# Softmax attention of a two-layer encoder step: value products with the values stationary, in the array's column halves, and a transposition of their results

**Profiler page.** One profiled execution on the slowest core, in us unless ns is written; L12 is line 12 of the kernel. 1 busy time (PEld: TensorE's weight loads), 2 busy tenths in 40 slices (PEclk: granted clock), 3 DMA queues, 4 the chain that ended last, 5 costly groups with the idle time before them and its releaser, 6 DMA issues.

```text
span 2092.8 us, 38977 instructions
## 1 busy us (share of the span) xinstructions
PE 2058.7 (98%) x16360; PEld 2007.5 (96%) x16360; DVE 1394.1 (67%) x2017; ACT 984.1 (47%) x1536; POOL 140.2 (7%) x170
## 2 busy tenths in 40 slices
PE   8999999999999999999999999999999999999996
PEld 8999999999889999999999999999988899999996
DVE  7777577545547867668786766864545587685775
ACT  7445254332554635435563543532435565362551
POOL 1001000001110000000000000000020100000001
PEclk9999999999999999999999999999999999999998
DMA  6556463222214556646354653522231246464632
GB/s 200 142 143 169 134 162 99 91 72 95 85 63 122 149 160 169 169 124 159 110 149 125 174 158 112 151 81 85 80 128 63 86 119 160 131 165 118 166 99 72
DMA packets 98623, 263.54 MB, mean 126 GB/s; under 512 B 16273, under 2 KB 16321, under 8 KB 98449
## 3 DMA queue, kind: packets, MB, share of 16 engines
q1 hardware_dynamic: 74608, 200.13, 29.1%
q0 software_dynamic: 23840, 60.92, 14.8%
HBM read 253.71 MB, written 11.44 MB: 127 GB/s over the span
## 4 chain that ended last, share of the span: by engine, by line
PE 92%; DVE 4%; ACT 2%; issue 1%; DMA 0%; DVEq 0%; SPq 0%; ACTq 0%
PE pu L690 30%; PE pu L799 20%; PE px L799 20%; PE px L690 14%; PE px L976 2%; PE px L943 1%; PE px L954 1%; DVE S L1510 1%; PE px L719 1%; PE px L754 1%; PE px L914 0%; PE px L848 0%; DVE wl L1540 0%; DVE wl L1531 0%; PE px L885 0%
## 5 line engine op out<-in xcount | busy, mean ns | idle before, releaser
L1082 ACT ACTIVATE wh<-raw 128x1024 fp32r<-128x1024 f32 (+1 forms) x116 | 118.0, 1017 | 343.2 <-PE pu L690 227.8
L690 PE MATMUL pu<-zh,wh 128*128 128x272 f32 x1056 | 231.3, 300 | 2.5 <-DVE wl L1499 1.5
L690 PE MATMUL pu<-zh,wl 128*128 128x272 f32 x1056 | 218.0, 288 | 0.0
L690 PE MATMUL pu<-zl,wh 128*128 128x272 f32 x1056 | 218.0, 288 | 0.0
L1499 DVE TENSOR_TENSOR wl<-raw,wh 128x1024 fp32r<-128x1024 f32 (+2 forms) x140 | 163.1, 1165 | 48.2 <-ACT wh L1082 39.0
L690 PEld LDWEIGHTS pu<-zh,wh 128*128 128x128 f32 x1056 | 163.9, 188 | 23.3 <-issue 16.6
L690 PEld LDWEIGHTS pu<-zl,wh 128*128 128x128 f32 x1056 | 165.9, 188 | 0.0
L690 PEld LDWEIGHTS pu<-zh,wl 128*128 128x128 f32 x1056 | 165.3, 189 | 0.0
L588 POOL DMA_DIRECT2D raw_y<-in_gate_up x86 | 75.0, 872 | 1303.1 <-DMA raw_y<-in_gate_up 1303.1
L1531 DVE TENSOR_TENSOR wl<-raw,wh 128x1024 fp32r<-128x1024 f32 x86 | 105.2, 1224 | 59.8 <-ACT wh L1112 59.5
L1112 ACT ACTIVATE wh<-raw 128x1024 fp32r<-128x1024 f32 x86 | 91.1, 1060 | 109.8 <-PE px L799 37.6
(11 more groups left out here) (323 smaller groups left out, 6463.9 us busy)
## 6 DMA issues: line engine op xcount, KB each, us to landing
raw<-in_gate_up SPq DMA_DIRECT2D x88, 512.0 KB, 4.0
raw_y<-in_gate_up SPq DMA_DIRECT2D x88, 512.0 KB, 3.9
raw_y<-in_gate_up POOLq DMA_DIRECT2D x86, 512.0 KB, 5.5
raw<-in_down SPq DMA_DIRECT2D x64, 512.0 KB, 3.6
raw<-in_w_in SPq DMA_DIRECT2D x50, 512.0 KB, 3.4
raw_q<-in_gate_up SPq DMA_DIRECT2D x86, 256.0 KB, 4.1
raw<-in_down SPq DMA_DIRECT2D x32, 384.0 KB, 3.6
raw<-in_w_out SPq DMA_DIRECT2D x16, 512.0 KB, 3.5
```

The costliest lines, as they stand in the source:

```text
L690: mm = pe.matmul(out[:, a, 0:HALF], w[slot][:, k * P:(k + 1) * P], z[:, k, a * HALF:(a + 1) * HALF], start=(first and n == 0), stop=(last ...
L1082: act.activation(unit_hi[slot][0:rows, 0:columns], raw_of(("unit", U))[0:rows, 0:columns], ACT.Copy)\
```

**Starting point.**

| what | value |
|---|---|
| device time, median of 3 runs | 2096.35 us (2096.33 to 2097.89) |
| the profiled execution: span | 2092.8 us |
| TensorE matmul busy | 2058.7 us (98%), 16360 instructions |
| TensorE weight load busy | 2007.5 us (96%) |
| VectorE busy | 1394.1 us (67%) |
| ScalarE busy | 984.1 us (47%) |
| chain that ended last | PE 92%, DVE 4%, ACT 2%, issue 1% |
| of it, value products (L976) | 2.1% |
| of it, scores (L943) and transpositions of the exponentials (L954) | 1.4% and 1.1% |
| matmul instructions at L976, both layers | 352 (bv) + 64 (cv) = 416 |
| stretch 529 to 636 us (steps of layer 0): busy | PE 106.16, DVE 57.37, ACT 61.84 us of 107.00; clock 1.00 |

**Reference program.**

```python
def attend(q, k, v, bias, valid):
    s = jnp.einsum('bihd,bjhd->bhij', q, k).astype(jnp.float32) * (q.shape[-1] ** -0.5)
    s = s + bias[None].astype(jnp.float32)
    if valid is not None:
        s = jnp.where(valid, s, -1e30)
    p = jax.nn.softmax(s, axis=-1).astype(v.dtype)
    return jnp.einsum('bhij,bjhd->bihd', p, v)
```

**Patch.** For each pair, the value product takes the values (128 keys x 64) as the stationary operand and the transposed exponentials (128 keys x rows) as the moving one; the two heads write to partitions 0 to 63 and 64 to 127 of one bank, and their products alternate. The result, head dimension by query, is copied by ScalarE (`pair_turn`) to one of two slots in `sq_tmp`, and a transposition (`pair_back`, use `PB`) turns it back one step later. The scaled copy to `oB` reads that use, and the sums of the norm move by one step. There is one step more in the same range of slots.

```diff
--- before.py
+++ after.py
@@ -94,7 +94,7 @@
         gla += [("KT", t), ("AT", t)] * (t < NTT) + [("O", t - 1)] * (t >= 1) + [("U", t)] * (t < NTT)
 
     spread(gla, 3 * KT + 3, 7 * KT)
-    spread([("PAIR", m) for m in range(PAIRS + 2)], 8 * KT + 2, 16 * KT - 6)
+    spread([("PAIR", m) for m in range(PAIRS + 3)], 8 * KT + 2, 16 * KT - 6)
     at[(15, 4)] = [("MERGE", 0)]
     at[(15, 5)] = [("MERGE", 1)]
     return at
@@ -282,6 +282,7 @@
                      raw[1][:, :], raw_y[1][:, :, :].rearrange("p t c -> p (t c)")]
         first_hi, first_lo = [wh[0], yh, wh[1], yh], [wl[0], yl, wl[1], yl]
         unit_hi, unit_lo = wh + [yh], wl + [yl]
+        turned = sq_tmp[:, 0:2 * P].rearrange("p (s t) -> p s t", s=2)
         squares_out = tmp[:, :, :].rearrange("p a t -> p (a t)")
 
         pu = [ctx.enter_context(nc.psum_tensor(f"pu{s}", [P, 2, 512], f32)) for s in range(2)]
@@ -395,14 +396,15 @@
             elif kind in ("MERGE", "A_SUMS"):
                 pass
             elif kind == "PAIR":
-                uses += [("PT", 2 * n - 2), ("PT", 2 * n - 1)] * (1 <= n <= PAIRS) + [("PV", n - 2)] * (n >= 2)
+                uses += [("PT", 2 * n - 2), ("PT", 2 * n - 1)] * (1 <= n <= PAIRS)
+                uses += [("PV", n - 2)] * (2 <= n <= PAIRS + 1) + [("PB", n - 3)] * (n >= 3)
                 uses += [("SC", 2 * n), ("SC", 2 * n + 1)] * (n < PAIRS)
             else:
                 uses.append((kind, n))
         use_no = {u: n for n, u in enumerate(uses)}
 
         pe_out = Signal(sem("pe_out"), uses)
-        act_free = Signal(sem("act_free"), [u for u in uses if u[0] in ("AVT", "O", "V", "PT", "PV")])
+        act_free = Signal(sem("act_free"), [u for u in uses if u[0] in ("AVT", "O", "V", "PT", "PV", "PB")])
         dve_free = Signal(sem("dve_free"), [u for u in uses if u[0] in ("KT", "AT", "SC")])
         state_made = Signal(sem("state_made"), [(tt, c, t) for tt in range(NTT)
                                                 for c in range(2 if tt < NTT - 1 else 1) for t in range(2)])
@@ -964,6 +966,7 @@
                         wait_for(pe, act_free, layer, ("V", NTT - 1))
                         pe.wait_ge(cv_loaded, 16 * layer + 16)
                     out = use(layer, ("PV", m))
+                    tiles = []
                     for par in range(2):
                         h = ITEMS[2 * m + par][1]
                         wait_for(pe, act_free, layer, ("PT", 2 * m + par))
@@ -972,10 +975,20 @@
                         else:
                             vs = [(P, cv[0:P, kt, h * HD:(h + 1) * HD]) for kt in range(2)]
                             vs += [(DEC, bv[0:DEC, NTT - 1, h * HD:(h + 1) * HD])]
-                        for kt, (nk, v) in enumerate(vs):
-                            mm = pe.matmul(out[0:rows, par * HD:(par + 1) * HD], pt[0:nk, (2 * m + par) % 4, kt * P:kt * P + rows], v,
-                                           start=(kt == 0), stop=(kt == len(vs) - 1))
+                        tiles.append(vs)
+                    for kt, both in enumerate(zip(*tiles)):
+                        for par, (nk, v) in enumerate(both):
+                            mm = pe.matmul(out[par * HD:(par + 1) * HD, 0:rows], v,
+                                           pt[0:nk, (2 * m + par) % 4, kt * P:kt * P + rows],
+                                           start=(kt == 0), stop=(kt == len(tiles[0]) - 1), skip_group_check=True)
                     mm.then_inc(*pe_out.of(("PV", m)))
+
+                def pair_back(m):
+
+                    rows = TT[ITEMS[2 * m][0]][1]
+                    out = use(layer, ("PB", m))
+                    wait_for(pe, act_free, layer, ("PV", m))
+                    pe.transpose(out[0:rows, 0:P], turned[:, m % 2, 0:rows], ident[:, :]).then_inc(*pe_out.of(("PB", m)))
 
                 def merge(n):
 
@@ -1017,8 +1030,10 @@
                         if 1 <= n <= PAIRS:
                             item_transposes(2 * n - 2)
                             item_transposes(2 * n - 1)
-                        if n >= 2:
+                        if 2 <= n <= PAIRS + 1:
                             pair_values(n - 2)
+                        if n >= 3:
+                            pair_back(n - 3)
                         if n < PAIRS:
                             item_scores(2 * n)
                             item_scores(2 * n + 1)
@@ -1397,19 +1412,28 @@
                         act.activation(d3[0:DEC, 2, 0:DEC], s3[0:DEC, 2, 0:DEC], ACT.Copy)\
                             .then_inc(*act_free.of(("PT", n)))
 
+                def pair_turn(m):
+
+                    rows = TT[ITEMS[2 * m][0]][1]
+                    wait_for(act, pe_out, layer, ("PV", m))
+                    if m >= 2:
+                        wait_for(act, pe_out, layer, ("PB", m - 2))
+                    act.activation(turned[:, m % 2, 0:rows], bank(use_no[("PV", m)])[:, 0:rows], ACT.Copy)\
+                        .then_inc(*act_free.of(("PV", m)))
+
                 def pair_out(m):
 
                     if m == 0:
                         wait_for(act, pool_ready, layer, "zero_oB")
-                    wait_for(act, pe_out, layer, ("PV", m))
+                    wait_for(act, pe_out, layer, ("PB", m))
                     for par in range(2):
                         qt, h = ITEMS[2 * m + par]
                         rows = TT[qt][1]
                         wait_for(act, rinv_made, layer, (qt, h))
                         copy = act.activation(oB[0:rows, qt, h * HD:(h + 1) * HD],
-                                              bank(use_no[("PV", m)])[0:rows, par * HD:(par + 1) * HD], ACT.Copy,
+                                              bank(use_no[("PB", m)])[0:rows, par * HD:(par + 1) * HD], ACT.Copy,
                                               scale=rinv[0:rows, qt, h:h + 1])
-                    copy.then_inc(*act_free.of(("PV", m)))
+                    copy.then_inc(*act_free.of(("PB", m)))
 
                 def step(kind, n):
                     if kind == "O":
@@ -1432,8 +1456,10 @@
                         if 1 <= n <= PAIRS:
                             item_probs(2 * n - 2)
                             item_probs(2 * n - 1)
-                        if n >= 2:
-                            pair_out(n - 2)
+                        if 2 <= n <= PAIRS + 1:
+                            pair_turn(n - 2)
+                        if n >= 3:
+                            pair_out(n - 3)
                         if n < PAIRS:
                             item_exp(2 * n)
                             item_exp(2 * n + 1)
@@ -1907,7 +1933,7 @@
                 def item_sum(n):
                     qt, h = ITEMS[n]
                     rows = TT[qt][1]
-                    wait_for(dve, act_free, layer, ("PV", n // 2))
+                    wait_for(dve, act_free, layer, ("PB", n // 2))
                     head_sum(("B", qt, h), oB[0:rows, qt, h * HD:(h + 1) * HD],
                              ssq[0:rows, qt, A_HEADS + h:A_HEADS + h + 1])
 
@@ -1944,9 +1970,9 @@
                         if 1 <= n <= PAIRS:
                             item_inverse(2 * n - 2)
                             item_inverse(2 * n - 1)
-                        if n >= 3:
-                            item_sum(2 * n - 6)
-                            item_sum(2 * n - 5)
+                        if n >= 4:
+                            item_sum(2 * n - 8)
+                            item_sum(2 * n - 7)
                         if n < PAIRS:
                             item_bias(2 * n)
                             item_bias(2 * n + 1)
```

**Forecast.** The prediction took TensorE's instruction pace as the bound: 45 - 29 = 16 us saved, less 3 us of bank waits, net 13 us. It forecast 2083 us, with a range of 2075 to 2093.

**Effect.** The kernel needs nearly the same time, 0.3% less.

The changed kernel takes 2089.08 us (median of 6 runs, 2088.59 to 2091.41) against 2096.09 us for the kernel before in the same comparison (2093.61 to 2097.89). The ratio is 0.997 with a 95% interval of 0.996 to 0.998: about 6 us less, with 4 to 8 us in the interval. The profiled execution has a span of 2087.0 us against 2092.8 us.

A forecast was written before the change was run, and what follows sets the result against it.

The forecast's parts named there:

- What bounds the stretch: Changed stretch of the attention: TensorE bounds it, busy 106.16 of 107.00 us, so the pace of its instructions counts.
- added ScalarE work as free: ScalarE: 40 more copies of about 0.3 us, about 12 us in its slack, none on the chain.
- two column halves at once: New value products: column halves overlap, giving half the full-width pace, 0.055 to 0.06 us each.
- the load sets the pace of the old products: Old value products: 64 columns moved per 128 x 128 weight load, yet 0.12 us apart, so the load sets the pace.
- What the products saved: Value products, both layers: about 45 us before, then about 18 us plus about 5 us for the sample tile.
- The step that failed: 40 added transpositions: 0.11 us each, some 0.15 with the change of operands, 6 us in all.
- bank waits: Six uses a step in four banks: scores wait for copies of the step's transpositions, 0.05 to 0.1 us a step, 3 us.
- The way to a slower kernel: Value products: halves don't overlap with 128 rows, products save nothing, additions cost about 9 us, 2105 us; slower chance 0.08.

**Why the prediction was wrong.**

It forecast 2083 us in a range of 2075 to 2093, a net gain of 13 us; the gain is 6 to 7 us (2089.08 against 2096.09 us). The direction was right, and so was the main mechanism: products in the array's two column halves run side by side, which saved 19.6 us. The size was off by half, because each change of the array's use costs 0.15 us, and the forecast had 0.04 us for it. Times for both layers below are sums over TensorE's instructions in the attention's steps, from the start of one kind of work to the start of the next.

- **What bounds the stretch.** The forecast took TensorE's instruction pace as the bound, and added ScalarE work as free. That held: the chain stays 92% TensorE and 2% ScalarE, and the 40 added copies, 32 of 0.28 us and 8 of 0.20 us, stand nowhere on it.
- **The main cause: two column halves at once.** The forecast was 0.055 to 0.06 us for each product, from half the full-width pace. Groups of 4, 8, 12 and 16 products take 0.37, 0.59, 0.81 and 1.02 us, which is 0.055 us for each and 0.15 us on top for each group. In the trace the products of the two heads start 0.007 us apart, and the next two 0.11 us later. With all products of one head ahead of those of the other, only four of each head ran side by side: the same instructions took 1.51 us for sixteen, the products rose from 13.5 to 18.8 us a layer, and the kernel took 2098.5 us, as much as before (ratio 1.0009). So the pace was right. The forecast took it from products of the linear attention on 64 x 64 parts of the array, 0.038 us each, and read two halves in them; by their starts four run at once, within 0.034 us, and the next four 0.11 us later. It also said that the load sets the pace of the old products. That fits them: with 64 columns moving they start every 0.11 us for a load of 128 columns and, in the query tile of 32 rows, every 0.06 us for one of 32. But in the new ones 128 columns move, and in one half alone they too start every 0.11 us, though the load is half as wide. So it is the second half that pays, and not the narrower load.
- **What the products saved.** It was 19.6 us, where the forecast had 22. The old ones took 46.6 us for its 45, the new ones 27.0 us for its 23: the 0.15 us on top was left out, 4.8 us for the 32 groups of 128 rows.
- **The step that failed: the change of the array's use.** The forecast put the transposition back, the one added for each pair of heads, at "some 0.15" us, 0.11 us for itself and 0.04 us for the change of operands, 6 us in all. It takes 0.26 us between the products and the scores, 0.21 us for the sample tile (the query tile of 32 rows). Moved behind full-array transpositions it took 0.11 us, and the last one of a layer, between products of the projection, takes 0.11 us too, so the other 0.15 us is paid for going from one use of the array to another (full array, column halves, row halves). The Trainium skill, "TensorEngine Tiling (Array Packing)", section "Key Properties", says that changing the tiling mode drains TensorE. By that rule a lone full-array instruction between the halves is dear, and the trace agrees, with 0.26 against 0.11 us. The transpositions back make 10.4 us for both layers, with 1.5 us of waits in them, so 8.9 us by themselves. The way into the column halves has the same price, and the forecast had no term for it: the first product starts 0.09 to 0.10 us later behind the transpositions of the exponentials once it uses the halves, in 24 steps, 2.3 us.
- **What comes back as bank waits.** The forecast was 0.05 to 0.1 us a step, 3 us. The waits are there, but in few steps: the scores wait for ScalarE's copy of the transposed exponentials in four steps of each layer, 0.54 us more in two and 0.3 us more in two, against one wait of 0.7 us in the kernel before, which is 2.0 us net for both layers. The transpositions of the exponentials, which also wait for ScalarE, took another 0.4 us. Spreading the kernel before over 23 steps, the one change of the schedule, cost nothing in one run (2096.74 against 2096.78 us) or in its trace (50.1 against 50.3 us a layer).
- **The way to a slower kernel** was that the halves don't overlap with all 128 rows in use, 2105 us. They do overlap; where the order of the products took most of the overlap away, the kernel took 2098.5 us.

Summed with what was measured: 19.6 us saved on the products, 8.9 paid for the turn back, 2.3 for the way into the halves, 2.0 for the waits for copies and 0.4 for those for exponentials, which is 6.0 us net. The measured ratio 0.997 is 6.3 us. Of the 7 us that the forecast had too much, 2.4 are in the products, 2.9 in the turn back and 2.7 in what it had no term for; the waits for copies gave 1 us back. With the swap alone and no turn back the kernel took 2081.5 us, ratio 0.9931 or 14.5 us less, so the turning back of results gives up over half of what the halves bring.

The swap itself is what the Trainium skill lists in "TensorEngine Tiling (Array Packing)", section "When to Use Tiling", for a moving free dimension of 64 or less: stationary and moving operand exchanged, and two column tiles. The trace agrees that it pays here, 0.055 against 0.11 us for a product.

**What to carry to other kernels.**

Products that move few columns for each wide weight load can be put side by side in the array's column halves, if the halves take turns in the instruction stream at least every four instructions. Look at the pace of a group from its length in the chain, not at the mean of one instruction, which hardly moved (272 to 283 ns) while the group halved. Count each change of the array's use on TensorE's path, here 0.15 us, which is more than a full-array instruction of 0.11 us, and put a full-array instruction beside other full-array ones. If the result comes out turned, first see whether the reader can take it as it is, for the turn back cost 8 to 10 us of the 15 us gained here.

**What the runs showed of the hardware that was not expected.**

- One transposition took 0.11 us behind full-array work and 0.26 us behind column halves or behind 32-row transpositions.
- Products in the two column halves started 0.007 us apart, and each half kept the 0.11 us of the full array.
- With all rows in use, products with a load of 128 columns and 64 moving, or 64 loaded and 128 moving, started every 0.11 us in one part of the array, and those with 32 loaded and 64 moving, or 64 loaded and 32 moving, every 0.06 us: the wider of the two sets the pace in these rows. Twelve of the sample tile still took as long as twelve of a full tile with one head after the other (1.15 and 1.07 us), because going between 128 and 32 rows made the next product start 0.15 us after the one before, three times in a group.
- With one head after the other, the second half's first four products ran beside the first half's last four, in groups of 8, 12 and 16 alike. So four in one half and then four in the other took 0.59 us, as when they took turns; only longer runs in one half lost the overlap.
